# Strided keys over an input ordered per core, with its local window in front; a plain first query; a new division of the weight slots

## The diff under test

The transposed input of each core is now in the core's own order: the 196 positions of its local window first, then the other 316. The window comes from `xw`, which was loaded before as well, so that only 316 columns are loaded as `xt` and split; the high and low parts of the window (`xth`, `xtl`, first 196 columns) replace `xwh` and `xwl` and serve queries, local values and strided keys. The rotary tables and the masks follow each core's order, and the rotation of strided keys reads its bank with a stride of 4. The first query is computed by plain float32 matmuls from the chunk as loaded. The slots are divided anew (9, 4, 2, 3); the turned slots, which lie on `xth` and `xtl`, are free with the local ones. The scores of step 3 move ahead of the turn of query 4, and ScalarE copies query 3 between the two halves of a split.

```diff
+REST = S - WIN
...
-         if what in ("local", "gate") or what == "k" and c >= LOCALS or what == "q" and (c < 2 or c > LOCALS)]
+         if what in ("local", "gate") or what == "k" and c >= LOCALS or what == "q" and (c == 1 or c > LOCALS)]
...
-RING, TURNED_SLOTS, NAT_SLOTS, LOCAL_SLOTS = 8, 4, 2, 4
+RING, TURNED_SLOTS, NAT_SLOTS, LOCAL_SLOTS = 9, 4, 2, 3
...
-        if n == AT["k", STEPS - 1]:
-            free += [(t, "turned") for t in turned]
         if n == AT["local", PAIRS - 1]:
 
-            free += [(t, "weighed" if t == local[2] else "local") for t in (*local[:2], local[3], local[2])]
+            free += [(t, "weighed" if t == local[-1] else "local") for t in (*turned, *local)]
...
-def key_tables():
-    c, s = angles(np.arange(S).reshape(KEYS, RES).T.reshape(-1))
+def keys_of(core):
+
+
+    first = window_of(core).min()
+    rest = np.arange(REST)
+    return np.concatenate([window_of(core), np.where(rest < first, rest, -1)])
...
-        key = np.arange(KEYS)[None, None, :] * RES + np.arange(RES)[:, None, None]
-        ok = (key <= token[:, :, None]) & ((token[:, :, None] - key) % step == 0)
+        key = keys_of(core).reshape(KEYS, RES).T[:, None, :]
+        ok = (key >= 0) & (key <= token[:, :, None]) & ((token[:, :, None] - key) % step == 0)
...
+                xrest = sb("xrest", [P, KT, REST], F32, raw)
...
-            xwh = at("xwh", [P, KT, WIN], F32R)
-            xwl = at("xwl", [P, KT, WIN], F32R)
+            krot = at("krot", [P, 2, 2, S])
+            qrow = at("qrow", [ROWS, 2, CW])
...
-            krot = at("krot", [P, 2, 2, S])
-            qrow = at("qrow", [ROWS, 2, CW])
+            at("slots_end", [P, 992])
...
-                if before == "turned":
-                    sp.wait_ge(k_ready, key_parts(STEPS - 1))
-                elif before == "local":
+                if before == "local":
...
-                sp.dma_start(xnat[:, 2 * half:2 * half + 2, :], xt_in[:, 2 * half:2 * half + 2, :]).then_inc(xt_loaded[half], 16)
+                sp.dma_start(xrest[:, 4 * half:4 * half + 4, :], xt_in[:, 4 * half:4 * half + 4, :]).then_inc(xt_loaded[half], 16)
...
-                    mm(o, xwh[:, k, 0:ROWS], high[:, k, :], start=k == 0, stop=False)
-                    mm(o, xwl[:, k, 0:ROWS], high[:, k, :], start=False, stop=False)
-                    last = mm(o, xwh[:, k, 0:ROWS], low[:, k, :], start=False, stop=k == KT - 1)
+                    mm(o, xth[:, k, 0:ROWS], high[:, k, :], start=k == 0, stop=False)
+                    mm(o, xtl[:, k, 0:ROWS], high[:, k, :], start=False, stop=False)
+                    last = mm(o, xth[:, k, 0:ROWS], low[:, k, :], start=False, stop=k == KT - 1)
...
-                        mm(o, xwh[:, k, ws], high[:, k, :], start=k == 0, stop=False)
-                        mm(o, xwl[:, k, ws], high[:, k, :], start=False, stop=False)
-                        last = mm(o, xwh[:, k, ws], low[:, k, :], start=False, stop=k == KT - 1)
+                        mm(o, xth[:, k, ws], high[:, k, :], start=k == 0, stop=False)
+                        mm(o, xtl[:, k, ws], high[:, k, :], start=False, stop=False)
+                        last = mm(o, xth[:, k, ws], low[:, k, :], start=False, stop=k == KT - 1)
...
-            for i in range(LOCALS, STEPS):
-                if i > LOCALS:
-                    queries(i)
-                    strided_keys(i, 0)
+            scores(LOCALS - 1)
+            turn_q(LOCALS)
+            strided_keys(LOCALS, 1)
+            for i in range(LOCALS + 1, STEPS):
+                queries(i)
+                strided_keys(i, 0)
...
-                act_(xwh[:, ks, :], xw[:, ks, :], ACT.Copy).then_inc(xw_high, 1)
+                act_(xth[:, ks, 0:WIN], xw[:, ks, :], ACT.Copy).then_inc(xw_high, 1)
+            copy_q(0)
             high(0)
-            copy_q(0)
-            high(1)
             copy_q(1)
             high_inputs(0)
             exps(0)
...
-            high(2)
+            high_half(1, 0)
             copy_q(3)
+            high_half(1, 1)
...
-                b = bank[:, K_BANK + hh, :]
-                cos, sin = keytab[:, 0, :], keytab[:, 1, :]
-                tt(krot[:, hh, 0, :], b, cos, ALU.mult)
-                tt(krot[HALF:, hh, 1, :], b[0:HALF, :], sin[0:HALF, :], ALU.mult)
-                tt(krot[0:HALF, hh, 1, :], b[HALF:, :], sin[HALF:, :], ALU.mult).then_inc(k_terms, 1)
+
+                b = bank[:, K_BANK + hh, :].rearrange("p (j r) -> p r j", r=RES)
+                cos, sin, by_cos, swapped = (t.rearrange("p (r j) -> p r j", r=RES) for t in (
+                    keytab[:, 0, :], keytab[:, 1, :], krot[:, hh, 0, :], krot[:, hh, 1, :]))
+                tt(by_cos, b, cos, ALU.mult)
+                tt(swapped[HALF:, :, :], b[0:HALF, :, :], sin[0:HALF, :, :], ALU.mult)
+                tt(swapped[0:HALF, :, :], b[HALF:, :, :], sin[HALF:, :, :], ALU.mult).then_inc(k_terms, 1)
...
-                tt(xwl[:, ks, :], xw[:, ks, :], xwh[:, ks, :].bitcast(F32), ALU.subtract).then_inc(xw_low, 1)
-            low(0)
+                tt(xtl[:, ks, 0:WIN], xw[:, ks, :], xth[:, ks, 0:WIN].bitcast(F32), ALU.subtract).then_inc(xw_low, 1)
             rope_local(0)
             rope_local(1)
-            low(1)
+            low(0)
             rope_q(0)
             mask(0)
             rope_local(2)
             rope_q(1)
             mask(1)
             rope_q(2)
-            low(2)
+            low(1)
...
-                add(xtl[:, ks, :], xnat[:, a, :].rearrange("p (k n) -> p k n", n=S), xth[:, ks, :].bitcast(F32),
-                    ALU.subtract).then_inc(xt_low, 1)
+                add(xtl[:, ks, WIN:], xrest[:, ks, :], xth[:, ks, WIN:].bitcast(F32), ALU.subtract).then_inc(xt_low, 1)
...
-        own = {"xt": seen.reshape(KEYS, RES, KT, P).transpose(3, 2, 1, 0).reshape(P, RES, D),
+        keys = keys_of(core)
+        seen = np.where(keys[:, None] >= 0, rows_of[np.maximum(keys, 0)], np.float32(0))
+        own = {"xt": seen[WIN:].reshape(REST, KT, P).transpose(2, 1, 0),
                "xnat": seen.reshape(KEYS, RES, D),
+               "key_tab": key_tables(core).reshape(P, 2, S),
```

More of the change, by code:

```diff
@@ L162, in angles, with key_tables @@
     return np.cos(ang).astype(np.float32), np.sin(ang).astype(np.float32)
-def key_tables():
-    c, s = angles(np.arange(S).reshape(KEYS, RES).T.reshape(-1))
+def keys_of(core):
+    first = window_of(core).min()
+    rest = np.arange(REST)
+    return np.concatenate([window_of(core), np.where(rest < first, rest, -1)])
+def key_tables(core):
+    c, s = angles(np.maximum(keys_of(core), 0).reshape(KEYS, RES).T.reshape(-1))
     return np.concatenate([np.vstack([c, c]), np.vstack([s, -s])], axis=1)
@@ L259, in layer @@
             with ExitStack() as raw:
+                xrest = sb("xrest", [P, KT, REST], F32, raw)
+            with ExitStack() as raw:
                 xnat = sb("xnat", [P, RES, D], F32, raw)
@@ L583, in queries @@
                         split_half(n, k // 4)
-                        if i == 0:
+                        if i == 1:
                             pe.wait_ge(xw_low, k // 4 + 1)
-                    mm(o, xwh[:, k, 0:ROWS], high[:, k, :], start=k == 0, stop=False)
-                    mm(o, xwl[:, k, 0:ROWS], high[:, k, :], start=False, stop=False)
-                    last = mm(o, xwh[:, k, 0:ROWS], low[:, k, :], start=False, stop=k == KT - 1)
+                    mm(o, xth[:, k, 0:ROWS], high[:, k, :], start=k == 0, stop=False)
+                    mm(o, xtl[:, k, 0:ROWS], high[:, k, :], start=False, stop=False)
+                    last = mm(o, xth[:, k, 0:ROWS], low[:, k, :], start=False, stop=k == KT - 1)
                 last.then_inc(q_ready, 1)
@@ L965, in high_inputs @@
                 sc.wait_ge(xt_loaded[a // 2], 16)
-                act_(xth[:, 2 * a:2 * a + 2, :], xnat[:, a, :].rearrange("p (k n) -> p k n", n=S), ACT.Copy).then_inc(xt_high, 1)
+                ks = slice(2 * a, 2 * a + 2)
+                act_(xth[:, ks, WIN:], xrest[:, ks, :], ACT.Copy).then_inc(xt_high, 1)
             def exps(i):
@@ L1483 @@
         "w": np.stack([chunk(what, c) for what, c in ORDER[1:]]),
-        "key_tab": key_tables().reshape(P, 2, S),
         "conv": np.concatenate([conv_w[0].reshape(CONV * FT, P), conv_b[0].reshape(FT, P)]).T,
@@ L1493 @@
         win = padded[window_of(core) + HALO + BACK]
-        seen = np.where(np.arange(S)[:, None] <= tokens_of(core).max(), rows_of, np.float32(0))
-        own = {"xt": seen.reshape(KEYS, RES, KT, P).transpose(3, 2, 1, 0).reshape(P, RES, D),
+        keys = keys_of(core)
+        seen = np.where(keys[:, None] >= 0, rows_of[np.maximum(keys, 0)], np.float32(0))
+        own = {"xt": seen[WIN:].reshape(REST, KT, P).transpose(2, 1, 0),
                "xnat": seen.reshape(KEYS, RES, D),
+               "key_tab": key_tables(core).reshape(P, 2, S),
                "xw": win.reshape(WIN, QUARTERS, KT // QUARTERS, P).transpose(1, 3, 2, 0), "core_tab": core_tables(core),
```

## What the kernel has to compute

```python
qkv = (h @ w_in).reshape(B, S, 3, 3, 8, 128)          # groups, q/k/v, heads
q, k = rotary(qkv[:, :, :, 0]) * 128 ** -0.5, rotary(qkv[:, :, :, 1])
for g, (window, dilation) in enumerate(((128, 1), (512, 4), (2048, 16))):
    o, lse = dilated_window_group(q[:, :, g], k[:, :, g], v[:, :, g], window, dilation)
w = softmax(stack(lses), axis=0)
y = sum(w[..., None] * stack(outs)) @ w_out
x = layer_norm(alpha * x + y)
gate, val = split(x @ w_up)
x = layer_norm(alpha * x + (silu(conv3(gate) + conv_b) * val) @ w_down)
```

## Where the time went without the edit

| | |
|---|---|
| time, median of 3 runs | 338.86 us (337.97 to 355.96) |
| the profiled execution: its time, its span | 336.64 us, 334.6 us |
| TensorE (matmul) busy | 319.1 us, 95% |
| VectorE, ScalarE, GpSimd busy | 206.6, 118.4, 86.6 us |
| DMA moved | 85.25 MB, mean 255 GB/s, about 335 GB/s where it runs without a break |
| granted clock of TensorE, cores | 0.992 to 0.996 |

### Profiler output for the unedited kernel

The page is one execution under the profiler, slowest core; times in us unless marked ns, Lnnn a source line. Parts: engine busy times, 40 slices in busy tenths (PEclk is TensorE's granted clock), DMA queues, the critical chain, the costliest instruction groups (busy, mean ns, idle before and its releaser), DMA issues.

```text
span 334.6 us, 6493 instructions; the slowest of 8 cores (333.9 to 334.6 us)
## 1 busy us (share of the span) xinstructions
PE 319.1 (95%) x2745; PEld 264.8 (79%) x2745; DVE 206.6 (62%) x355; ACT 118.4 (35%) x222; POOL 86.6 (26%) x49
## 2 busy tenths in 40 slices
PE   4979999999999999999999999999999999999992
PEld 4979866878788888888899988888658977887651
DVE  1165683979986985998697742221447775555244
ACT  2123535245024615231535732222711844333110
POOL 0011745192936484386612000000010000000001
PEclk9999999999999999999999999999999999999997
DMA  7999999999543517071529999999999999999101
GB/s 176 305 334 333 346 329 333 344 343 326 198 168 84 178 72 253 0 253 40 212 89 272 353 345 338 337 344 339 350 357 327 337 322 347 329 337 333 75 2 31
DMA packets 13292, 85.25 MB, mean 255 GB/s; under 512 B 1616, under 2 KB 2384, under 8 KB 3792
## 3 DMA queue, kind: packets, MB, share of 16 engines
q1 hardware_dynamic: 13184, 84.71, 75.8%
q10 hardware_dynamic: 80, 0.13, 0.1%
HBM read 84.58 MB, written 0.26 MB: 254 GB/s over the span
## 4 chain that ended last, share of the span: by engine, by line
PE 60%; issue 23%; DMA 9%; SPq 4%; DVE 1%; ACT 1%; POOL 0%; POOLq 0%; DVEq 0%
PE bank L563 9%; PE bank L565 9%; DMA ring<-in_w 9%; PE bank L564 9%; PE bank L711 5%; PE bank L719 2%; PE bank L653 2%; PE bank L654 2%; PE bank L655 2%; PE bank L788 2%; PE bank L587 2%; PE bank L588 2%; PE bank L586 2%; SPq L451 2%; PE bank L698 2%
## 5 line engine op out<-in xcount | busy, mean ns | idle before, releaser
L1128 DVE TENSOR_TENSOR ring_low<-ring,wh 128x1024 fp32r<-128x1024 f32 x34 | 58.4, 1753 | 26.1 <-ACT wh L952 25.9
L952 ACT ACTIVATE wh<-ring 128x1024 fp32r<-128x1024 f32 x50 | 50.3, 1049 | 15.5 <-DMA ring<-in_w 15.5
L563 PE MATMUL bank<-xth,wh 128*128 128x512 f32 x128 | 51.7, 404 | 0.0
L564 PE MATMUL bank<-xtl,wh 128*128 128x512 f32 x128 | 50.5, 394 | 0.0
L565 PE MATMUL bank<-xth,ring_low 128*128 128x512 f32 x128 | 50.5, 394 | 0.0
L1418 POOL TENSOR_TENSOR ring_low<-ring,wh 128x1024 fp32r<-128x1024 f32 x16 | 46.2, 2907 | 12.1 <-ACT wh L952 12.1
L1432 POOL TENSOR_TENSOR krot<-krot 128x512 f32<-128x512 f32 x16 | 23.8, 1490 | 44.6 <-DVE krot L1156 44.6
L973 ACT ACTIVATE p<-p,stats 128x128 f32<-128x128 f32 (+1 forms) x24 | 9.9, 413 | 55.1 <-DVE stats L1189 55.1
L565 PEld LDWEIGHTS bank<-xth,ring_low 128*128 128x128 f32 x128 | 24.0, 188 | 6.0
L563 PEld LDWEIGHTS bank<-xth,wh 128*128 128x128 f32 x128 | 24.0, 188 | 5.8 <-issue 0.8
L564 PEld LDWEIGHTS bank<-xtl,wh 128*128 128x128 f32 x128 | 24.1, 188 | 5.0
(11 more groups left out here) (185 smaller groups left out, 630.9 us busy)
## 6 DMA issues: line engine op xcount, KB each, us to landing
ring<-in_w SPq DMA_DIRECT2D x46, 1024.0 KB, 16.8
later<-in_w SPq DMA_DIRECT2D x24, 1024.0 KB, 17.8
ring<-in_w SPq DMA_DIRECT2D x4, 512.0 KB, 17.7
xnat<-in_xt SPq DMA_DIRECT2D x2, 1024.0 KB, 26.1
xnat<-in_xnat SPq DMA_DIRECT2D x1, 2048.0 KB, 17.8
norms<-in_norms SPq DMA_DIRECT2D x1, 1921.0 KB, 17.7
ring<-in_first SPq DMA_DIRECT2D x4, 256.0 KB, 5.5
xw<-in_xw SPq DMA_DIRECT2D x4, 196.0 KB, 5.0
```

Source lines behind the costliest of these rows:

```text
L563: mm(o, high[:, k, cs], xth[:, k, :], start=k == 0, stop=False)
L564: mm(o, high[:, k, cs], xtl[:, k, :], start=False, stop=False)
L952: act_(wh[m % SPLITS][:, hs], slot(n)[:, hs], ACT.Copy).then_inc(high_ready, 1)
L1128: tt(slot_low(n)[:, hs], slot(n)[:, hs], wh[m % SPLITS][:, hs].bitcast(F32), ALU.subtract).then_inc(low_dve, 1)
```

## A guess before measuring

Weight DMA bounds the kernel up to about 47 us, then TensorE, with the DMA close behind from 172 us. 338.9 less 1.2 gain plus 3.3 stall sums to 341.0 us; expected 340.5, range 336 to 344.

## On the chip

The edit cost 1.4% of the run time.

The changed kernel takes 343.27 us (median of 4, 341.87 to 344.37) against 339.08 us for the kernel before in the same comparison: 1.014 times, 95% interval 1.011 to 1.017. It is 4.2 us slower: less than 2%, but clear of the noise. One execution of the kernel before, of 355.96 us, was in a slow state and is left out of the ratio.

The account below looks back on a forecast made before the run.

Parts of the forecast that it names:

- No change beyond 2%, at 340.5 us.: Whole kernel: expected 340.5 us, range 336 to 344; within 2% at chance 0.92, faster 0.03, slower 0.05.
- Gain: 1.2 us: Start of the kernel, up to the strided keys and query 4: smaller inputs and new orders save 1.2 us.
- the gap in front of the turn of query 4: TensorE before query 4's turn: a gap of about 0.5 us, filled by the scores moved ahead.
- the plain first query would give nothing: First query: costs TensorE slightly more, saves its split wait; next local key chunk hardly lands earlier, so nought.
- the wait for a copy: TensorE before the turn at 47.56 us: 0.45 us behind a copy queued after a split, removed by ScalarE's new order.
- Its stream ends 4.8 us later against TensorE.: Weight DMA, value chunks waiting for late slots: idles 8 us, less 3.1 for one chunk fetched early; ends 4.8 us later.
- About 1.5 us: Last rounds: slack between the SiLU at 306.5 us, plus product, and the down projection due at 309.3 us.
- The other 3.3 become a stall.: Last rounds: stream lateness beyond the slack of about 1.5 us stalls the kernel for 3.3 us.
- The sum: Whole kernel: 338.9 us less 1.2 gain plus 3.3 stall gives 341.0 us, within 2%.
- The strongest way out on the slower side: Weight stream falls a full 9 us behind, each later gate chunk stalls TensorE: 346 us; slower by over 2% 0.05.

## Review

### Why the prediction was right in direction and short in both of its sizes

The main cause of the loss: the memory that the local values now read is also the memory of four weight slots, so these slots come free at 194 us instead of 171.5. The weight stream starves there and ends 8.7 us later against TensorE, and ScalarE's in-order queue turns a late gate chunk into a stall of TensorE in the last rounds. With the late release alone put into the kernel before, it took 349.5 us for 338.3; with the old slots put back into the changed kernel, it took 336.1 us for 343.3.

Point by point:

- **No change beyond 2%, at 340.5 us.** Measured 343.3 us, 1.4% over the kernel before, inside the range of 336 to 344 but close to its upper end.
- **"Gain: 1.2 us" up to the last part (the eleven rounds of gate, value and down).** The mechanism held, the size was short: 2.3 us, as a mean over the cores (the first strided matmul at 45.8 us for 47.2, 1.5 us; 0.8 us more to the first gate copy, where 0.5 was forecast for the gap in front of the turn of query 4). The forecast named 0.45 and 0.5 us, which make 0.95 and not 1.2. That the plain first query would give nothing was right: at its turn the kernels are level (28.20 and 28.17 us). Of the 1.5 us, 1.1 were won between the turns of queries 2 and 3 (4.26 us for 5.33). The forecast counted there only the wait for a copy that was visible on one core; the kernel before also waited for the padded query on six cores (0.3 us each) and for a query chunk on two (0.2 and 0.4 us), and none of these waits is left. VectorE's writes of the padded queries were slowed too: 2.42 us for the one at 38.88 us, while GpSimd ran four input subtractions over 9.5 us; with the smaller input the same instruction took 0.73 us and GpSimd 6.1 us.
- **"Its stream ends 4.8 us later against TensorE."** This is the step that failed in size: measured against the start of the last part, the last gate chunk landed 8.7 us later (54.3 us in for 45.6). The forecast took 8 us of idle DMA less 3.1 for a chunk fetched early (which is 4.9), and did not reckon with the norm tables, 1,921 KB, which had left at 189.7 us. They are issued in order behind three output chunks, two of which now wait for turned slots, and left at 194.8 us; from 190 to 195 us the DMA was 35% busy on the slowest core. With the norm tables issued ahead of those chunks the landing moved up by 3.4 us, most of the missing 3.9 us; the rest stays open.
- **"About 1.5 us" of slack in the last rounds.** Measured 2.1 us: the landing moved 8.7 us and the last part grew 6.6 (67.0 to 73.6 us). The slope beyond that slack is one to one. From the landing of the last gate chunk to the last down projection it is 19.3 us as a mean in the changed kernel, with the early norm tables and with the late slots alone in the kernel before, though that chunk lands 54.3, 51.0 and 57.8 us in. The forecast had read the slack from 309.3 us, the row of a value copy; in the kernel before the down projection began at 309.1 us, and its hidden values were ready at 307.1, 2.0 us ahead.
- **"The other 3.3 become a stall."** 6.6 us, by the same error of the stream. The chain itself (late chunk, split, SiLU, product, down projection) was as told: 7.0 and 7.5 us of waits for the chunk on ScalarE, then 1.2 and 3.1 us of TensorE waiting for hidden values. With the splits behind the copies and the SiLU, and the stream just as late, the last part was 4 us shorter (339.5 us in all).
- **The sum.** Both errors are in it with opposite signs: 1.1 us of gain too little, 3.3 us of stall too little. The sum of 341.0 us was 2.3 us low; that the errors partly cancel is luck.
- **"The strongest way out on the slower side", 346 us.** It was reached by neither its time nor its reason: it let the stream fall 9 us behind because no early chunk made up for it. The stream did fall 8.7 us behind, but with the early chunk; without the ninth ring slot, in the kernel before with the late release, it fell 12.2 us behind and the kernel took 349.5 us.

The Trainium skill has in "Perfetto Trace Analysis", section "Tensor Engine Instruction (MATMUL, LD_WEIGHTS)", that ScalarE and VectorE take their work in strict order; here the trace agrees, as the value copy and the SiLU ran only after a split that had waited 7 us for its chunk. The Trainium skill's page "SBUF — State Buffer", section "SBUF: two separate sides", says that a VectorE instruction with two inputs in SBUF and a GpSimd instruction that reads SBUF take a shared port pair as an exclusive lock, for a whole instruction; the 2.42 us write beside GpSimd's subtractions (four in 9.5 us, 2.4 us each; the write takes 0.41 us at 30.77 us, with GpSimd idle) is in keeping with that.

What stays open: how the 1.5 us won before the strided keys split between the smaller load, the smaller subtraction and the new order of ScalarE; no run takes them apart. Nor is it shown why the kernel before takes 338.3 us as a rule when its profiled execution took 336.6.

### What to carry to other kernels

Before a buffer takes on a second, later reader, ask what else waits for its memory: here the reuse saved 6 us of VectorE's work and 0.8 MB of loads, and held four prefetch slots back by 22 us. A prefetch stream that runs full over the rest of the kernel has to be judged by its last chunk, not by the stretch in which it idles, where nothing waits for it; and a load behind a blocked one in the same queue is late with it, however free its own memory is. Where an in-order engine prepares a chunk rounds ahead, put that work behind whatever the present round needs, so that less waits behind a late chunk: here it gave back 3.8 us, though the next round's gate copy still stood behind the split.

### What the runs showed of the hardware

- The granted clock fell in the stalled part. In the kernel before it is 1.00 in every stretch up to 320 us. On all cores of the changed kernel but one the stretch from 300 to 310 us shows 0.71 or 0.83 instead of 1.00, after TensorE had idled for some us. On the slowest core TensorE idled from 302 to 305 us; the clock was then 0.50, the lower of its two levels (1.2 of 2.4 GHz), from 305 to 311 us and came back while TensorE worked without a break. This cost little while the DMA was the limit: from the landing of the last gate chunk to the last down projection it was 19.04 to 19.33 us on seven cores. On the one with 0.83 from 310 to 320 us it was 20.69 us.
- The cores of one execution differ little while TensorE sets the pace and more once the DMA does: spans 333.9 to 334.6 us before, 336.2 to 340.4 us after, with landings of the last gate chunk from 301.7 to 304.7 us before and from 307.8 to 311.8 us after.
